# Sample pages two at a time on both halves of TensorE's output rows, and six instead of four down products as pairs

## The chip, the cores and the metric

One Trainium2 chip with its 8 cores. All cores run the same program on different data: each core owns one block of 128 prompt tokens and one sample row of 4 new tokens, and no core talks to another. The metric is the device time of the slowest core in microseconds.

## The reference, cut to what matters

One decoder layer, run for a prompt group (1024 tokens) and a sample group (8 rows of 4 new tokens with 1024 cached positions in 8 pages of 128). The parts that the change touches are the attention of the sample group over its cached pages, and the second feed-forward with the norm behind it.

```
x <- LN1(alpha*x + 0.5*SwiGLU_1(x))
h = x @ w_in  -> q, k, v, conv_in, gates
A = stick-breaking attention(q, k, v):
    z = q.k/sqrt(d) + b_sb[h];  log_keep = log_sigmoid(-z)
    after = reverse_cumsum(log_keep) - log_keep
    a = exp(log_sigmoid(z) + after);  o = a @ v
    (sample rows: k, v = cached pages followed by the 4 new tokens)
B = Conformer conv module(conv_in)
mix = (sigmoid(g_a)*(A @ w_proj_a) + sigmoid(g_b)*B) @ w_out
x <- LN2(alpha*x + mix)
x <- LN3(alpha*x + 0.5*SwiGLU_2(x)),   SwiGLU: (silu(x@gate) * (x@up)) @ w_down
```

Sizes: width 1024 (8 blocks of 128, `KB`), 16 heads of 64, feed-forward 2816 (22 blocks of 128, `FT`). Everything is float32.

## The kernel before, in words

Activations lie transposed (features on the 128 rows, tokens along the columns). Weights are read as 294 tiles of 128x1024 f32. Each is loaded by SyncE's queue into one of 3 (later 5) buffers `raw`, copied by ScalarE to a rounded part `wh` (line 411), and VectorE or GpSimd subtracts to get the remainder `wl` (line 416); `wh` and `wl` are rings of 4 (later 8) tiles. A product is then high x high + high x low + low x high. Semaphores written by hand order everything; each engine runs its own list.

**The slots.** After a first feed-forward over the near tokens (`xa`), the first feed-forward over the far tokens (`xb`, 640 columns as two halves of 320) runs in 44 slots; slots with an up tile issue 48 matmuls of 320 columns (line 460), and after every fourth slot stand two down tiles (line 777). All other work is hung into the slots, and each engine goes through the slots in the same order. The sample group is one such piece: `sample_pe`, `sample_act`, `sample_dve` and `sample_pool`.

- *Slots 20 to 23, scores.* `q_rows` holds the 4 new queries of all 16 heads as 64 columns. For two pages a slot, TensorE does 8 matmuls a page (line 1153; one for each block of 128 features; 64 output rows, 128 columns) into rows 0 to 63 of two PSUM banks. The page's count `s_scores` goes up with its last one. Page 0's eight are done before page 1's eight begin.
- *Loading of pages.* Three buffers `pg` (`ASLOTS`). GpSimd issues an indirect DMA for each page of keys (r = 0 to 7) and of values (r = 8 to 15) at line 1244, once the buffer's page before is used: for keys a wait on `s_scores`, for values on `sv_used`. Its other work in these slots is line 416.
- *Slots 24 to 26, the chain.* VectorE adds the bias (line 1219, two instructions of 64x512), GpSimd clips, ScalarE does exp and ln, VectorE max, scan and subtraction, ScalarE exp (line 1203). In slot 26 TensorE turns the result (line 1162), for which it waits for that exp.
- *Slots 27 to 31, values.* `sample_values_pe`: first the 4 new tokens (k = 0), then a page for each k = 1 to 8, two k a slot: two matmuls each (line 1188, 64 output rows, 512 columns) that add up in rows 0 to 63 of banks 4 and 5.
- *Slots 31 and 32.* ScalarE copies the two banks to `zs` (line 1213), TensorE turns them (line 1172), VectorE stores the result (line 1240), behind `lo_part` (line 540) in its list. From slot 32 on the near heads follow: TensorE multiplies `va_all` and `at_a` for the two heads of a pair (line 1280), the even head to output rows 0 to 63, the odd one to rows 64 to 127, one after the other for each of 3 blocks. For the far heads line 1685 does the same with 5 blocks.

**The second feed-forward** (`ff2_pe`, `ff2_act`, `ff2_dve`, 132 columns). Round j does the two up tiles of j + 2 (`own_linear`, lines 473 and 475) and the down tile of j. A product done "as a pair" takes two matmuls: `wh` against both parts of the operand (264 columns) and `wl` against the high part (132 columns); the two halves are added later by VectorE. Of the 8 output blocks of a down tile the first 4 are done as pairs (lines 1939 and 1941), the other 4 as three matmuls of 132 columns (line 1945). The eight share banks 4 to 7, where they add up over all 22 rounds. The up tiles use banks 0 to 3, two for even and two for odd j; up tile j waits for VectorE to have read that of j - 2 (`g_sum`, `u_sum`). VectorE's round: read the gate product (line 481), `wl` of one weight tile, read the up product (481), `wl`, gate times up (1999), `wl`, low part of the product (2003).

**The end.** VectorE adds blocks 4 to 7 to `acc2` (line 2008), sums the halves of blocks 0 to 3 (line 2010) and adds them (line 2013). TensorE takes the mean over all blocks: 8 matmuls (line 494), four after 2008 and four after 2013. Then centre, squares, variance (line 501), scaling and output. `keep_warm` are matmuls whose result nobody reads.

Of the kernel before, what the change touches and what calls it, by code (L numbers as in the profile page):

```python
# [203 lines left out]
def job_kept(job):  # L204
# [32 lines left out]
    "op_hi", "op_lo", "mask_in", "qs_zero", "qs_set", "s_new", "s_scores", "s_z", "s_capped", "s_e", "s_l", "s_sp",  # L237
    "s_scan", "s_log", "s_a", "s_turned", "s_at", "sv_used", "om_done", "so_out", "so_kept",
    "az_out", "az_done", "a_capped", "a_e", "a_l", "a_sp", "a_scan", "a_carry", "a_loga", "a_a", "a_turned", "a_at", "a_pair", "a_o",
# [11 lines left out]
def build(nc, A, O):  # L251
    with ExitStack() as top:
# [21 lines left out]
        ident = sb("ident", [P, P])  # L274
        smask, b_rows = sb("smask", [SROWS, DQ]), sb("b_rows", [SROWS, 1])
        lnp, bgate, bdw = sb("lnp", [P, 8, KB]), sb("bgate", [P, 2 * KB]), sb("bdw", [P, KB])
# [859 lines left out]
        def page_slot(r):  # L1136
            return r % ASLOTS

        def sample_pe(pe, s):
            if s == PAGE_SLOT + 1:  # L1140
# [24 lines left out]
            if VALUE_SLOT <= s < VALUE_SLOT + 5:  # L1165
                for k in (2 * (s - VALUE_SLOT), 2 * (s - VALUE_SLOT) + 1):
                    if k <= PAGES:
                        sample_values_pe(pe, k)
            if s == PAIR_SLOT:
                pe.wait_ge(S["om_done"], 2)  # L1170
# [5 lines left out]
        def sample_values_pe(pe, k):  # L1176

            rows = DQ if k == 0 else P
            if k == 0:
                pe.wait_ge(S["s_at"], 2)  # L1180
                v = v_new
            else:
                r = PAGES + k - 1
                pe.wait_ge(S[f"page_in{page_slot(r)}"], 16 * (r // ASLOTS + 1))
                v = pg[:, page_slot(r), :]
            block = PAGES if k == 0 else k - 1
# [28 lines left out]
        def sample_dve(dve, s):  # L1215
            if s == CHAIN_SLOT:
                dve.wait_ge(S["s_scores"], PAGES)
                for half in range(2):
                    dve.tensor_scalar(zs[:, 512 * half:512 * (half + 1)], ps[0:SROWS, 4 + half, :], b_rows[:, 0:1], None,
                                      ALU.add).then_inc(S["s_z"], 1)  # L1220
                dve.wait_ge(S["s_new"], 1)
                dve.scalar_tensor_tensor(out=zs[:, SEQ:KEYS], in0=ps[0:SROWS, 6, 2 * P:2 * P + DQ], scalar=b_rows[:, 0:1],
                                         in1=smask[:, :], op0=ALU.add, op1=ALU.add).then_inc(S["s_z"], 1)
            elif s == CHAIN_SLOT + 1:
# [7 lines left out]
                dve.tensor_tensor(es[:, :], zs[:, :], es[:, :], ALU.subtract).then_inc(S["s_log"], 1)  # L1232
            elif s == PAIR_SLOT:
                lo_part(dve, cyx, cy, 1)
# [684 lines left out]
        def ff2_pe(pe):  # L1919
            pe.wait_ge(S["ln_log"], 2)  # L1920

            def up(j):
                for k, sem in ((0, "g_sum"), (1, "u_sum")):
                    if j >= 2:
                        pe.wait_ge(S[sem], j - 1)
                    own_linear(pe, PLACE["f2", j, k], 2 * (j % 2) + k, lambda kb: x2[:, kb, :, :], NQ,
                               ("x2_lo", range(1, KB + 1)) if j == 0 and k == 0 else None)

            def down(j):
# [25 lines left out]
            keep_warm(pe, 2, 2)  # L1955
            ln_pe(pe, 2, acc2, 0, "y_sum", [3] * (KB // 2) + [1] * (KB // 2))
            keep_warm(pe, 1, 2)
            ln_pe_var(pe, 2, 1, lsq)
# [23 lines left out]
        def ff2_dve(dve):  # L1982
            for j in range(FT):
                if j >= 2:
                    dve.wait_ge(S["g_silu"], j - 1)
                dve.wait_ge(S["w_used"], used("f2", j, 0))
                both_halves(dve, hbuf[:, j % 2, :], 2 * (j % 2), NQ).then_inc(S["g_sum"], 1)
                n = W_FF2 + KB + 3 * j - 3
                lows_dve(dve, n + 1)
                if j >= 2:  # L1990
# [3 lines left out]
                h = hbuf[:, 2 + j % 2, :]  # L1994
                both_halves(dve, h, 2 * (j % 2) + 1, NQ).then_inc(S["u_sum"], 1)
                lows_dve(dve, n + 2)
# [9 lines left out]
            dve.wait_ge(S["acc2_done"], KB)  # L2006
            halves = [acc2[:, half, :] for half in HALVES]
            dve.scalar_tensor_tensor(out=halves[1], in0=halves[1], scalar=ALPHA, in1=ps[:, 4:8, 2 * NQ:3 * NQ],
                                     op0=ALU.mult, op1=ALU.add).then_inc(S["y_sum"], 1)
# [3 lines left out]
            dve.scalar_tensor_tensor(out=halves[0], in0=halves[0], scalar=ALPHA, in1=hbuf[:, 0:4, :],  # L2013
                                     op0=ALU.mult, op1=ALU.add).then_inc(S["y_sum"], 1)
# [185 lines left out]
```

## Time and profile before

| | us |
|---|---|
| time, median of 3 runs (lowest, highest) | 1388.78 (1387.62, 1476.88) |
| the profiled execution, its own time | 1388.56 |
| its span on core 0, the slowest (fastest core) | 1386.8 (1382.5) |
| TensorE matmuls busy | 1341.2 (97%) |
| VectorE, ScalarE, GpSimd busy | 759.1, 589.7, 345.1 |
| mean granted TensorE clock by core | 0.990 to 0.992 |

Busy is the time in which at least one instruction of the engine was under way. The chain of work that ended last is followed back from the last instruction; its shares by engine tell whose time the span is made of. A group of instructions has the mean duration of one, which for pipelined matmuls is longer than the distance from one to the next. An f32 matmul stands in the trace as two records, so the 16 matmuls of a slot's scores are "x32"; one on rounded operands (`wh`, `wl`) is one record.

### The profile page before, as it was taken

Reading aid. Unit: us, or ns where it says so; the run is one execution under the profiler, and the core shown is the slowest. Engines: PE = TensorE matmul, PEld = TensorE weight load, DVE = VectorE, ACT = ScalarE, POOL = GpSimd, SP = SyncE. Lnnn points to the kernel's source line nnn. Section 1 sums busy time; section 2 is a strip of 40 time slices with the busy share of each in tenths; the row PEclk is TensorE's granted clock in tenths of the full one; section 3 lists DMA queues with packets and bytes.
Section 4 is the critical chain, followed back from the end, with each engine's and each line's share of the span. In section 5 each row is a group of like instructions: output and inputs, shape, how many; then the busy total and the mean of one; then the engine's idle time right before and its main releaser. Section 6 shows DMA issues by size and latency. Waiting matters only on the chain.

```text
span 1386.8 us, 22484 instructions; the slowest of 8 cores (1382.5 to 1386.8 us)
## 1 busy us (share of the span) xinstructions
PE 1341.2 (97%) x9201; PEld 1289.2 (93%) x9201; DVE 759.1 (55%) x1259; ACT 589.7 (43%) x843; POOL 345.1 (25%) x174
## 2 busy tenths in 40 slices
PE   6999999999999999999999999999989999799997
PEld 6999999999999999999999879989888888789996
DVE  3232232235785858678414204697766655877773
ACT  5333433324543434434223213564464544455553
POOL 3555555555010020201335233232600000000000
PEclk9999999999999999999999999999999999899999
DMA  7543443422452534435643141221212122747880
GB/s 214 166 151 110 133 129 116 136 91 77 141 166 93 154 87 159 134 118 162 151 127 125 50 133 57 67 77 47 94 57 64 31 63 71 240 147 269 267 265 19
DMA packets 51998, 171.80 MB, mean 124 GB/s; under 512 B 7860, under 2 KB 10548, under 8 KB 51896
## 3 DMA queue, kind: packets, MB, share of 16 engines
q1 hardware_dynamic: 46528, 158.82, 36.9%
q0 software_dynamic: 2304, 8.39, 2.0%
q10 hardware_dynamic: 3064, 3.16, 1.1%
q8 instruction: 73, 1.20, 0.4%
q14 instruction: 29, 0.24, 0.1%
HBM read 167.92 MB, written 2.42 MB: 123 GB/s over the span
## 4 chain that ended last, share of the span: by engine, by line
PE 87%; DVE 8%; issue 2%; ACT 2%; DMA 1%; DVEq 0%; SPq 0%; ACTq 0%
PE ps L460 36%; PE ps L777 10%; PE ps L473 9%; PE ps L583 7%; PE ps L475 3%; PE ps L923 3%; PE ps L1619 3%; PE ps L1628 2%; PE ps L1945 2%; PE ps L1658 1%; PE ps L1188 1%; PE ps L1939 1%; PE ps L1153 1%; DVE wl L416 1%; PE ps L1423 1%
## 5 line engine op out<-in xcount | busy, mean ns | idle before, releaser
L416 POOL TENSOR_TENSOR wl<-raw,wh 128x1024 fp32r<-128x1024 f32 x123 | 298.6, 2442 | 580.7 <-ACT wh L411 580.4
L411 ACT CAST wh<-raw 128x1024 fp32r<-128x1024 f32 x236 | 244.0, 1046 | 385.9 <-PE ps L460 133.8
L460 PE MATMUL ps<-xb,wh 128*128 128x320 f32 x1408 | 267.2, 311 | 0.0
L460 PEld LDWEIGHTS ps<-xb,wh 128*128 128x128 f32 x1408 | 221.3, 189 | 4.8 <-issue 4.3
L460 PE MATMUL ps<-xa,wh 128*128 128x388 f32 x800 | 206.8, 340 | 0.0
L416 DVE TENSOR_TENSOR wl<-raw,wh 128x1024 fp32r<-128x1024 f32 x113 | 137.1, 1222 | 63.4 <-ACT wh L411 63.0
L460 PE MATMUL ps<-xb,wl 128*128 128x320 f32 x704 | 160.7, 309 | 0.0
L460 PEld LDWEIGHTS ps<-xa,wh 128*128 128x128 f32 x800 | 146.0, 188 | 0.0
L460 PE MATMUL ps<-xa,wl 128*128 128x388 f32 x400 | 135.9, 340 | 0.0
L854 DVE TENSOR_TENSOR acc_b<-acc_b,ps 128x640 f32<-128x640 f32 x80 | 65.6, 821 | 103.0 <-PE ps L777 103.0
L460 PEld LDWEIGHTS ps<-xb,wl 128*128 128x128 f32 x704 | 118.3, 189 | 0.0
L777 PE MATMUL ps<-ghb,wh 128*128 128x320 f32 x320 | 99.4, 311 | 0.5 <-DVE acc_b L854 0.5
L777 PE MATMUL ps<-ghb,wl 128*128 128x320 f32 x320 | 98.8, 309 | 0.0
L777 PE MATMUL ps<-glb,wh 128*128 128x320 f32 x320 | 98.8, 309 | 0.0
L649 DVE SCALAR_TENSOR_TENSOR tma<-tma,ps 128x388 f32<-128x388 f32 x22 | 12.3, 558 | 152.9 <-PE ps L460 147.6
L1008 DVE SCALAR_TENSOR_TENSOR taps<-glu,wdw,taps 128x162 f32<-128x162 f32 x224 | 83.6, 450 | 0.0
L473 PE MATMUL ps<-xa,wh 128*128 128x264 f32 (+1 forms) x320 | 79.2, 338 | 0.0
L460 PEld LDWEIGHTS ps<-xa,wl 128*128 128x128 f32 x400 | 75.1, 188 | 0.0
L835 DVE SCALAR_TENSOR_TENSOR tmb<-tmb,ps 128x640 f32<-128x640 f32 x22 | 18.0, 820 | 103.6 <-PE ps L460 103.5
L475 PE MATMUL ps<-xa,wl 128*128 128x132 f32 (+1 forms) x320 | 73.7, 230 | 0.0
L629 DVE TENSOR_TENSOR acc_a<-acc_a,ps 128x388 f32<-128x388 f32 x88 | 48.0, 557 | 30.9 <-PE ps L583 30.9
L777 PEld LDWEIGHTS ps<-ghb,wh 128*128 128x128 f32 x320 | 60.2, 188 | 2.7 <-issue 1.8
(286 smaller groups left out, 2804.8 us busy)
## 6 DMA issues: line engine op xcount, KB each, us to landing
raw<-in_w_tiles SPq DMA_DIRECT2D x262, 512.0 KB, 4.1
raw_more<-in_w_tiles SPq DMA_DIRECT2D x32, 512.0 KB, 5.1
acc_b<-in_xb_t SPq DMA_DIRECT2D x8, 320.0 KB, 4.4
acc_a<-in_xa_t SPq DMA_DIRECT2D x8, 194.0 KB, 7.9
x_scratch<-cy ACTq DMA_DIRECT2D x1, 528.0 KB, 2.7
out_k_t<-ka ACTq DMA_DIRECT2D x1, 528.0 KB, 10.5
x1o<-x_scratch ACTq DMA_DIRECT2D x1, 528.0 KB, 3.3
out_y_t<-x1o ACTq DMA_DIRECT2D x2, 264.0 KB, 2.1
```

Source lines behind the costliest of these rows:

```text
L411: act.copy(high(n), raw_tile(n)).then_inc(S["w_high"], 1)
L416: eng.tensor_tensor(low(n), raw_tile(n), high(n).bitcast(F32), ALU.subtract) \
L460: mm = pe.matmul(out, w(n, kb * P, (kb + 1) * P), x[:, part, kb, cols], start=(kb == 0 and k == 0), stop=(kb == KB - 1 and k == 2))
L473: pe.matmul(out.rearrange("p (h n) -> p h n", h=2), high(n, kb * P, (kb + 1) * P), both, start=(kb == 0), stop=False, skip_group_check=True)
L475: mm = pe.matmul(out[:, 0:width], low(n, kb * P, (kb + 1) * P), both[:, 0, :], start=False, stop=(kb == KB - 1), skip_group_check=True)
L583: mm = pe.matmul(ps[:, 4 + d % 4, 0:TA], w(n + k, d * P, (d + 1) * P), x[:, 2 * (g % 2) + k, :], start=(k == 0 and i == 0), stop=(k == 1 a ...
L629: dve.tensor_tensor(acc_a[:, d, :], acc_a[:, d, :], ps[:, 4 + d % 4, 0:TA], ALU.add) \
L777: mm = pe.matmul(ps[:, 2 * (d % 2) + c, 0:CH], w(n + k, d * P, (d + 1) * P), x[:, (2 * g + k) % 3, BOTH[c]], start=(k == 0 and i == 0), st ...
L854: dve.tensor_tensor(duo(acc_b[:, d, :]), duo(acc_b[:, d, :]), pset(d % 2), ALU.add) \
L923: mm = pe.matmul(ps[0:n, bank, 0:2 * P], xa[:, x, kb, cols], w(tile, off, off + 2 * P), start=(kb == 0 and k == 0), stop=(kb == KB - 1 and ...
L1008: dve.scalar_tensor_tensor(out=dst, in0=src, scalar=wdw[:, i, j:j + 1], in1=dst, op0=ALU.mult, op1=ALU.add).then_inc(S["tap_done"], 1)
L1619: mm = pe.matmul(ps[:, bank, 0:CH], w(tile, kb * P, (kb + 1) * P), xb[:, x, kb, BOTH[part]], start=(kb == 0 and k == 0), stop=(kb == KB - ...
```

## The change

Four edits, none of which changes what is loaded or when its load is issued in GpSimd's list.

1. **Scores.** The page pair of a slot is done together: for each of the 8 feature blocks the even page to output rows 0 to 63 of bank 4, then the odd page to rows 64 to 127 of bank 5 (`page_out`). TensorE waits for both pages first. In slot 24 VectorE takes the even pages from the lower rows and the odd ones from the upper rows; `b_rows` is there twice.
2. **Values.** The new tokens keep their two matmuls. The pages go in pairs, 4 pairs in slots 27 to 30: even pages add up in rows 0 to 63, odd ones in rows 64 to 127 of banks 4 and 5. Slot 31 has none. In slot 32 two added VectorE instructions (`om_sum`) sum the upper rows into `zs`, ahead of `lo_part`, and TensorE's turning waits for them.
3. **Down products.** Six output blocks as pairs, two as three matmuls, over banks 2 to 7. The up tiles have banks 0 and 1 only: up tile j waits for VectorE to have read that of j - 1.
4. **The end.** The first VectorE instruction has 2 blocks instead of 4, the sum of halves and the last one 6 instead of 4. Of the mean's 8 matmuls 2 stand ahead of the last of these and 6 behind it. The `keep_warm` matmuls write to banks 0 and 1.

```diff
+        def page_out(page):
+
+            h = page % 2
+            return ps[SROWS * h:SROWS * (h + 1), 4 + h, P * (page // 2):P * (page // 2 + 1)]
...
-                for page in (2 * (s - PAGE_SLOT), 2 * (s - PAGE_SLOT) + 1):
-                    slot = page_slot(page)
-                    pe.wait_ge(S[f"page_in{slot}"], 16 * (page // ASLOTS + 1))
-                    for e in range(KB):
-                        mm = pe.matmul(ps[0:SROWS, 4 + page // 4, P * (page % 4):P * (page % 4 + 1)],
-                                       q_rows[:, e * SROWS:(e + 1) * SROWS], pg[:, slot, e * P:(e + 1) * P],
-                                       start=(e == 0), stop=(e == KB - 1))
-                    mm.then_inc(S["s_scores"], 1)
+                first = 2 * (s - PAGE_SLOT)
+                for page in (first, first + 1):
+                    pe.wait_ge(S[f"page_in{page_slot(page)}"], 16 * (page // ASLOTS + 1))
+                for e in range(KB):
+                    for page in (first, first + 1):
+                        mm = pe.matmul(page_out(page), q_rows[:, e * SROWS:(e + 1) * SROWS],
+                                       pg[:, page_slot(page), e * P:(e + 1) * P], start=(e == 0), stop=(e == KB - 1))
+                        if e == KB - 1:
+                            mm.then_inc(S["s_scores"], 1)
...
+        def page_values_pe(pe, first):
+
+            for page in (first, first + 1):
+                r = PAGES + page
                 pe.wait_ge(S[f"page_in{page_slot(r)}"], 16 * (r // ASLOTS + 1))
...
             for n in range(2):
-                mm = pe.matmul(ps[0:SROWS, 4 + n, :], sat[0:rows, block, :], v[:, 512 * n:512 * (n + 1)],
-                               start=(k == 0), stop=(k == PAGES))
-            mm.then_inc(S["sv_used"], 1)
+                for page in (first, first + 1):
+                    h = page % 2
+                    mm = pe.matmul(ps[SROWS * h:SROWS * (h + 1), 4 + n, :], sat[:, page, :],
+                                   pg[:, page_slot(PAGES + page), 512 * n:512 * (n + 1)],
+                                   start=(page == 1), stop=(page >= PAGES - 2), skip_group_check=True)
+                    if n == 1:
+                        mm.then_inc(S["sv_used"], 1)
...
+                for h in range(2):
+                    dve.tensor_scalar(zs[0:SROWS, 0:SEQ].rearrange("p (i h k) -> p i h k", h=2, k=P)[:, :, h, :],
+                                      ps[SROWS * h:SROWS * (h + 1), 4 + h, :].rearrange("p (i k) -> p i k", k=P),
+                                      b_rows[SROWS * h:SROWS * (h + 1), 0:1], None, ALU.add).then_inc(S["s_z"], 1)
...
+                for n in range(2):
+                    dve.wait_ge(S["om_done"], n + 1)
+                    dve.tensor_tensor(zs[:, 512 * n:512 * (n + 1)], zs[:, 512 * n:512 * (n + 1)],
+                                      ps[SROWS:2 * SROWS, 4 + n, :], ALU.add).then_inc(S["om_sum"], 1)
                 lo_part(dve, cyx, cy, 1)
...
-                    if j >= 2:
-                        pe.wait_ge(S[sem], j - 1)
-                    own_linear(pe, PLACE["f2", j, k], 2 * (j % 2) + k, lambda kb: x2[:, kb, :, :], NQ,
+                    if j >= 1:
+                        pe.wait_ge(S[sem], j)
+                    own_linear(pe, PLACE["f2", j, k], k, lambda kb: x2[:, kb, :, :], NQ,
...
-                    bank = 4 + d % 4
-                    if d < 4:
+                    bank = 2 + d % 6
+                    if d < 6:
...
-            dve.tensor_reduce(hbuf[:, 0:4, :], ps[:, 4:8, 0:2 * NQ].rearrange("p d (h n) -> p d n h", h=2),
+            dve.tensor_reduce(hbuf[:, 0:6, :], ps[:, 2:8, 0:2 * NQ].rearrange("p d (h n) -> p d n h", h=2),
```

What stands in TensorE's list in slot 21 (`pg` are the page buffers, `qsb` the queries; the waits are named by their counts). Before:

```order
L1143 MATMUL ps<-ka,qsb 64x4 x7
L1153 MATMUL ps<-pg,qsb 64x128 [waits page_in2]
L1153 MATMUL ps<-pg,qsb 64x128 x7
L1153 MATMUL ps<-pg,qsb 64x128 [waits page_in0]
L1153 MATMUL ps<-pg,qsb 64x128 x7
L460 MATMUL ps<-xb,wh 128x320 [waits w_low_pool,acc_b,silu_done]
```

The same place of the changed kernel:

```order
L1103 MATMUL ps<-csq,avg 128x132 x3
L1148 MATMUL ps<-ka,qsb 64x4 [waits ln_cent]
L1148 MATMUL ps<-ka,qsb 64x4 x7
L1159 MATMUL ps<-pg,qsb 64x128 [waits page_in0,page_in2]
L1159 MATMUL ps<-pg,qsb 64x128 x15
L460 MATMUL ps<-xb,wh 128x320 [waits w_low_pool,acc_b,silu_done]
```

There are 16 matmuls before and now; the wait for the second page moved ahead of the first page's eight.

VectorE's list at the start of slot 32 (`zs` is the sum of the values, `cyx` the split operand of the conv branch, `cy` the result; - before, + now):

```order
 L854 TENSOR_TENSOR acc_b<-acc_b,ps 128x640 [waits acc_b,w_used]
 L841 TENSOR_TENSOR glb<-tmb,ghb 128x640 [waits prod_done,prod_hi]
+L1250 TENSOR_TENSOR zs<-zs,ps 64x512 [waits om_done] x2
 L540 TENSOR_TENSOR cyx<-cy,cyx 128x8x132 [waits op_hi]
-L1240 COPY cy<-ps 64x8x4 [waits op_lo,so_out]
-L1240 COPY cy<-ps 64x8x4
-L1346 SCALAR_TENSOR_TENSOR za<-ps,b_rep,mask 128x384 [waits az_out,mask_in]
```

One row is added, two instructions; those behind it keep their order under new line numbers.

TensorE's last round of the second feed-forward, from its last pair on (`hx` is the split hidden block, `wh_more` and `wl_more` the weight tile's parts). Before:

```order
L1939 MATMUL ps<-hx,wh_more 128x264
L1941 MATMUL ps<-hx,wl_more 128x132
L1945 MATMUL ps<-hx,wh_more 128x132 x2
L1945 MATMUL ps<-hx,wl_more 128x132
L1945 MATMUL ps<-hx,wh_more 128x132 x2
L1945 MATMUL ps<-hx,wl_more 128x132
L1945 MATMUL ps<-hx,wh_more 128x132 x2
L1945 MATMUL ps<-hx,wl_more 128x132
L1945 MATMUL ps<-hx,wh_more 128x132 x2
L1945 MATMUL ps<-hx,wl_more 128x132
L1808 MATMUL ps<-wdw,avg 128x240 x2
```

The last three pairs and the rest of the changed kernel:

```order
L1957 MATMUL ps<-hx,wh_more 128x264
L1959 MATMUL ps<-hx,wl_more 128x132
L1957 MATMUL ps<-hx,wh_more 128x264
L1959 MATMUL ps<-hx,wl_more 128x132
L1957 MATMUL ps<-hx,wh_more 128x264
L1959 MATMUL ps<-hx,wl_more 128x132
L1963 MATMUL ps<-hx,wh_more 128x132 x2
L1963 MATMUL ps<-hx,wl_more 128x132
L1963 MATMUL ps<-hx,wh_more 128x132 x2
L1963 MATMUL ps<-hx,wl_more 128x132
L1826 MATMUL ps<-wdw,avg 128x240 x2
```

Two of the four sets of three became sets of two, in each of the 22 rounds: 44 matmuls fewer, with the same number of columns in all.

## Rows read from the trace of the kernel before

**Rows 1.** The page: the span, and the chain that ended last by engine
```profile
span 1386.8 us, 22484 instructions; the slowest of 8 cores (1382.5 to 1386.8 us)
...
PE 87%; DVE 8%; issue 2%; ACT 2%; DMA 1%; DVEq 0%; SPq 0%; ACTq 0%
```

**Rows 2.** Stretches: start:end, length; busy PE, PEld, DVE, ACT, POOL; PEclk, DMA, GB/s
```profile
690.00:730.00 40.00, 40.00 (x308) 38.87 (x307) 4.55 (x5) 13.01 (x21) 17.37 (x12) 1.00 0.43 134
...
1310.00:1320.00 10.00, 10.00 (x89) 10.00 (x88) 7.30 (x12) 5.74 (x9) 0.00 (x0) 1.00 0.82 243
```

**Rows 3.** TensorE's timeline, slot 21: start, length, engine, line, operands, xrecords
```profile
700.71 3.69 PE L1153 MATMUL ps<-pg,qsb 128*64 128x128 f32 x32
704.33 0.86 PE L460 MATMUL ps<-xb,wh 128*128 128x320 f32 x4
```

**Rows 4.** TensorE's timeline, a pair of near heads and a pair of far heads
```profile
881.71 0.88 PE L1280 MATMUL ps<-at_a,va_all 128*64 128x128 f32 x12
882.52 0.92 PE L1290 MATMUL ps<-ka,qt 64*128 64x384 f32 x4
...
1163.66 1.31 PE L1685 MATMUL ps<-at_lo,vb_all 128*64 128x128 f32 x20
```

**Rows 5.** Line 1153 in slot 21: ns min/median/max of one weight load, first and last start
```profile
L1153 PEld LDWEIGHTS ps<-pg,qsb x32: 137/137/138, 700.7 to 704.0; 128*64 128x64 f32 x32
L1153 PE MATMUL ps<-pg,qsb x32: 272/273/303, 700.7 to 704.1; 128*64 128x128 f32 x32
```

**Rows 6.** TensorE's timeline, slots 28 and 29
```profile
798.70 3.65 PE L1188 MATMUL ps<-pg,sat 128*64 128x512 f32 x8
802.28 0.86 PE L460 MATMUL ps<-xb,wh 128*128 128x320 f32 x4
...
809.52 3.65 PE L1188 MATMUL ps<-pg,sat 128*64 128x512 f32 x8
```

**Rows 7.** Line 1244, issue to landing: the first 3, an issue, the 13 others
```profile
DMA to landing us min/median/max: 11.6/13.5/14.8
...
702.93 0.95 POOL L1244 DMA_INDIRECT pg<-in_cache_k,rows_i  x1 [7.60 <-PE ps L1153]
...
DMA to landing us min/median/max: 4.0/4.9/5.6
```

**Rows 8.** VectorE's timeline, slots 24 and 32; and TensorE's wait at line 1162
```profile
742.85 1.40 DVE L1219 TENSOR_SCALAR zs<-ps,b_rows 64x512 f32<-64x512 f32 x2
...
856.32 0.41 DVE L1240 COPY cy<-ps 64x32 f32<-64x32 f32 x2 [3.98 <-PE ps L1172]
...
PE ps L1162 <- ACT es L1203: 1.8, 1, 1.8
```

**Rows 9.** TensorE in the second feed-forward: end of gate tile 2; a down tile
```profile
1247.95 0.33 PE L473 MATMUL ps<-x,wh 128*128 128x264 f32 x1
...
1298.02 0.34 PE L1939 MATMUL ps<-hx,wh 128*128 128x264 f32 x1
...
1298.95 0.39 PE L1945 MATMUL ps<-hx,wh 128*128 128x132 f32 x2
...
1300.29 0.33 PE L473 MATMUL ps<-x,wh 128*128 128x264 f32 x1
```

**Rows 10.** VectorE reading the gate products, rounds 2, 9 and 18
```profile
1249.30 0.43 DVE L481 TENSOR_REDUCE hbuf<-ps 128x132 f32<-128x264 f32 x1
...
1290.68 0.43 DVE L481 TENSOR_REDUCE hbuf<-ps 128x132 f32<-128x264 f32 x1
...
1344.91 0.43 DVE L481 TENSOR_REDUCE hbuf<-ps 128x132 f32<-128x264 f32 x1
```

**Rows 11.** Timeline of VectorE and TensorE behind the last down tile
```profile
1371.30 0.70 DVE L2008 SCALAR_TENSOR_TENSOR acc<-acc,ps 128x528 f32<-128x528 f32 x1 [5.30 <-PE ps L1945]
1371.92 1.25 DVE L2010 TENSOR_REDUCE hbuf<-ps 128x528 f32<-128x1056 f32 x1
...
1373.21 0.71 DVE L2013 SCALAR_TENSOR_TENSOR acc<-acc,hbuf 128x528 f32<-128x528 f32 x1
...
1373.97 1.17 PE L494 MATMUL ps<-acc,avg 128*128 128x132 f32 x8 [0.74 <-DVE acc L2013]
```

More of the change, by code:

```diff
@@ L1165, in sample_pe @@
             if VALUE_SLOT <= s < VALUE_SLOT + 5:
-                for k in (2 * (s - VALUE_SLOT), 2 * (s - VALUE_SLOT) + 1):
-                    if k <= PAGES:
-                        sample_values_pe(pe, k)
+                if s == VALUE_SLOT:
+                    new_values_pe(pe)
+                if s < VALUE_SLOT + PAGES // 2:
+                    page_values_pe(pe, 2 * (s - VALUE_SLOT))
             if s == PAIR_SLOT:
-                pe.wait_ge(S["om_done"], 2)
+                pe.wait_ge(S["om_sum"], 2)
                 for m in range(KB):
@@ L1174, in sample_pe, with new_values_pe @@
                 mm.then_inc(S["so_out"], 1)
[L1176 to L1183, printed above, removed]
+        def new_values_pe(pe):
+            pe.wait_ge(S["s_at"], 2)
+            for n in range(2):
+                mm = pe.matmul(ps[0:SROWS, 4 + n, :], sat[0:DQ, PAGES, :], v_new[:, 512 * n:512 * (n + 1)],
+                               start=True, stop=False, skip_group_check=True)
+            mm.then_inc(S["sv_used"], 1)
+        def page_values_pe(pe, first):
+            for page in (first, first + 1):
+                r = PAGES + page
                 pe.wait_ge(S[f"page_in{page_slot(r)}"], 16 * (r // ASLOTS + 1))
-                v = pg[:, page_slot(r), :]
-            block = PAGES if k == 0 else k - 1
             for n in range(2):
-                mm = pe.matmul(ps[0:SROWS, 4 + n, :], sat[0:rows, block, :], v[:, 512 * n:512 * (n + 1)],
-                               start=(k == 0), stop=(k == PAGES))
-            mm.then_inc(S["sv_used"], 1)
+                for page in (first, first + 1):
[4 more added lines that the diff above has]
+                    if n == 1:
+                        mm.then_inc(S["sv_used"], 1)
         def sample_act(act, s):
@@ L1217, in sample_dve @@
                 dve.wait_ge(S["s_scores"], PAGES)
-                for half in range(2):
-                    dve.tensor_scalar(zs[:, 512 * half:512 * (half + 1)], ps[0:SROWS, 4 + half, :], b_rows[:, 0:1], None,
-                                      ALU.add).then_inc(S["s_z"], 1)
+                for h in range(2):
+                    dve.tensor_scalar(zs[0:SROWS, 0:SEQ].rearrange("p (i h k) -> p i h k", h=2, k=P)[:, :, h, :],
+                                      ps[SROWS * h:SROWS * (h + 1), 4 + h, :].rearrange("p (i k) -> p i k", k=P),
+                                      b_rows[SROWS * h:SROWS * (h + 1), 0:1], None, ALU.add).then_inc(S["s_z"], 1)
                 dve.wait_ge(S["s_new"], 1)
-                dve.scalar_tensor_tensor(out=zs[:, SEQ:KEYS], in0=ps[0:SROWS, 6, 2 * P:2 * P + DQ], scalar=b_rows[:, 0:1],
+                dve.scalar_tensor_tensor(out=zs[:, SEQ:KEYS], in0=ps[0:SROWS, 6, 2 * P:2 * P + DQ], scalar=b_rows[0:SROWS, 0:1],
                                          in1=smask[:, :], op0=ALU.add, op1=ALU.add).then_inc(S["s_z"], 1)
@@ L1233, in sample_dve @@
             elif s == PAIR_SLOT:
+                for n in range(2):
+                    dve.wait_ge(S["om_done"], n + 1)
+                    dve.tensor_tensor(zs[:, 512 * n:512 * (n + 1)], zs[:, 512 * n:512 * (n + 1)],
+                                      ps[SROWS:2 * SROWS, 4 + n, :], ALU.add).then_inc(S["om_sum"], 1)
                 lo_part(dve, cyx, cy, 1)
@@ L1954, in ff2_pe @@
                 down(j)
-            keep_warm(pe, 2, 2)
-            ln_pe(pe, 2, acc2, 0, "y_sum", [3] * (KB // 2) + [1] * (KB // 2))
-            keep_warm(pe, 1, 2)
+            keep_warm(pe, 2, 0)
+            ln_pe(pe, 2, acc2, 0, "y_sum", [3] * 6 + [1] * 2)
+            keep_warm(pe, 1, 1)
             ln_pe_var(pe, 2, 1, lsq)
@@ L2006, in ff2_dve @@
             dve.wait_ge(S["acc2_done"], KB)
-            halves = [acc2[:, half, :] for half in HALVES]
-            dve.scalar_tensor_tensor(out=halves[1], in0=halves[1], scalar=ALPHA, in1=ps[:, 4:8, 2 * NQ:3 * NQ],
+            dve.scalar_tensor_tensor(out=acc2[:, 6:8, :], in0=acc2[:, 6:8, :], scalar=ALPHA, in1=ps[:, 2:4, 2 * NQ:3 * NQ],
                                      op0=ALU.mult, op1=ALU.add).then_inc(S["y_sum"], 1)
-            dve.tensor_reduce(hbuf[:, 0:4, :], ps[:, 4:8, 0:2 * NQ].rearrange("p d (h n) -> p d n h", h=2),
+            dve.tensor_reduce(hbuf[:, 0:6, :], ps[:, 2:8, 0:2 * NQ].rearrange("p d (h n) -> p d n h", h=2),
                               mybir.AxisListType.X, ALU.add).then_inc(S["y_sum"], 1)
             dve.wait_ge(S["y_sum"], 2)
-            dve.scalar_tensor_tensor(out=halves[0], in0=halves[0], scalar=ALPHA, in1=hbuf[:, 0:4, :],
+            dve.scalar_tensor_tensor(out=acc2[:, 0:6, :], in0=acc2[:, 0:6, :], scalar=ALPHA, in1=hbuf[:, 0:6, :],
                                      op0=ALU.mult, op1=ALU.add).then_inc(S["y_sum"], 1)
@@ L2162 @@
     shared["b_heads"] = np.ascontiguousarray(np.broadcast_to(x["b_sb"].reshape(1, H), (P, H)))
-    shared["b_rows"] = np.ascontiguousarray(np.repeat(x["b_sb"].reshape(H), DQ).reshape(SROWS, 1))
+    shared["b_rows"] = np.ascontiguousarray(np.tile(np.repeat(x["b_sb"].reshape(H), DQ), 2).reshape(2 * SROWS, 1))
     blocks = feature_major(x["x_prompt"][0]).reshape(P, KB, NB, P)
```

8 lines of the change are left out of this document (4 added, 4 removed).

## The prediction

> **What bounds the kernel now.** I read the page first, for the chain that ended last: 87% of it is TensorE, in a span of 1386.8 us [rows 1]. Then the stretches in which the edits lie. From 690 to 730 us (scores) TensorE's matmuls fill 40.00 of 40.00 us while VectorE has 4.55, ScalarE 13.01 and GpSimd 17.37; in the second feed-forward they fill 10.00 of 10.00, with VectorE at 7.30 and the DMA engines at 0.82 [rows 2]. So a microsecond that TensorE saves in the sample slots is saved at the end, unless one of its operands comes late. In the second feed-forward the other engines have less room, and each must be followed. Last I read timelines for the distances between matmuls, which are what a stage costs; the duration of one, with its pipeline, is longer.
>
> **Scores.** The 32 records of a slot take from 700.71 to the next matmul at 704.33, 3.62 us [rows 3]. Without the last record's length of 0.273 us [rows 5], the distance from record to record is (3.69 - 0.273) / 31 = 0.110 us. The near heads are matmuls of the very same form (128 rows contracted, 64 output rows, 128 columns, f32) that already alternate between the two halves of the output rows: (0.88 - 0.273) / 11 = 0.055 us, and the far heads (1.31 - 0.273) / 19 = 0.055 us [rows 4]. That is half: two matmuls on the two halves run at the same time. The near group as a whole takes 882.52 - 881.71 = 0.81 us, of which 12 x 0.055 = 0.66 are this distance and 0.15 is for entering and leaving. A slot's scores then take 32 x 0.055 + 0.15 = 1.91 us and save 1.7; four slots save **6.8**. Bounds: at the near group's whole rate, 0.81 / 12 = 0.0675 us a record, a slot takes 2.16 and all save 5.8; with nothing lost at the edges (half of 3.62) they save 7.2.
>
> Against this stands that both halves need weights loaded over the same 128 rows. In the rows a load takes 0.137 us, yet records follow each other at 0.110 us [rows 5], and at 0.055 us in alternation [rows 4]; loads do run under other matmuls. The Trainium skill ("TensorE: Matmul & The Clock Gate", Part 3, The mechanism) says that a weight load overlaps with matmuls under way only when its row group is another one. By that rule the pairs here, which share the rows, would win nothing; by the rows they halve. I go by the rows, and the rule's outcome is a rival below.
>
> **Values.** Four matmuls (8 records) take 802.28 - 798.70 = 3.58 us [rows 6]. The 8 pages are four such groups, 14.3 us; the new tokens' two matmuls stay. No row shows 512 columns in alternation. The columns are what takes the time (0.44 us from record to record, four times that of 128 columns), so I take the half, 1.79, and 0.1 for the edges: 1.9, which saves 1.68 x 4 = **6.7**. Bounds: with the near group's whole ratio (0.0675 / 0.110 = 0.61) 5.6; with exactly half 7.2.
>
> **Do the pages come in time?** The pair now starts when both pages have landed, and both buffers come free at its end. GpSimd's list is unchanged, but of its two loads in a slot the first no longer waits in slots 28 and 29: its count is reached one slot earlier, since each slot has used up one page more. The second of the pair needed next is then the first to be issued after the pair. It was issued 702.93 - (700.71 + 1.81) = 0.41 us after the page that it waits for was done [rows 3, 7], and the loads from 689 us on landed 4.0 to 5.6 us after issue [rows 7]: at most 6.0 us after the pair. From the end of one group to the next TensorE works 809.52 - 802.28 = 7.24 us on the up tile [rows 6], in slots 21 and 22 somewhat longer. Cost 0, with 1.2 us of margin; this cover is thin, and gone it costs what landing exceeds 6.8 us by, in each of five slots.
>
> **Slot 24.** VectorE's two instructions keep their size (1.40 us for both [rows 8]), read the upper rows once and write with gaps. TensorE does wait for this chain, 1.8 us at line 1162 [rows 8], so any change there is paid in full. No row has the new form; I take 0 and, for the upper bound, the double: 1.4 us. **Slot 32.** The two adds of 64x512 cost about the same 1.4 us. Behind them in VectorE's list wait `lo_part`, line 1240 and the near scores. VectorE sat idle for 3.98 us before line 1240, waiting for TensorE [rows 8]; this idle time takes the 1.4 us. ScalarE's copies, on which they wait, are done in slot 31. Cost 0; 1.4 without that cover.
>
> **Down products.** Four pairs take 1298.95 - 1298.02 = 0.93 us, 0.233 each; four sets of three 1300.29 - 1298.95 = 1.34, 0.335 each [rows 9]. Two blocks in 22 rounds change form: 44 x 0.102 = 4.5 us. Can the others follow? TensorE's round becomes 6.03 - 0.20 = 5.82 us. VectorE's reading of the gate products came every (1290.68 - 1249.30) / 7 = 5.91 us up to round 9, and every (1344.91 - 1290.68) / 9 = 6.03 us behind it [rows 10]. So it first ran on its own at 5.91 and caught up, then went at TensorE's pace. With TensorE at 5.82 it falls back by 0.09 us a round. Its lag is 1249.30 - 1247.95 = 1.35 us in round 2 [rows 9, 10], and would be 1.35 + 19 x 0.09 = 3.1 in round 21. What this may reach is set by the new bank rule: the next gate tile starts one up tile (8 pairs, 1.87) and one down tile (2.07) later, 3.94 us, by which the reading of 0.43 must be done; the limit is 3.5. It just holds, so I take **4.4**; if VectorE sets the pace throughout, 22 x (6.03 - 5.91) = 2.6; bounds 2.6 and 4.5.
>
> **The end.** Nothing hides this. VectorE now takes 1373.92 - 1371.30 = 2.62 us for its three instructions [rows 11]. The first halves (0.70 to 0.40), the sum of halves grows by half (1.25 to 1.80; its slope from 0.43 at 264 elements [rows 10] to 1.25 at 1056 is 1.035 ns), the last likewise (0.71 to 1.00): with the same overlap 3.15, so +0.5. Behind it stand 6 instead of 4 mean matmuls, at 1.17 us for four [rows 11] another +0.5. Together **-1.0** (0.6 to 1.4).
>
> **Sum.** 6.8 + 6.7 + 4.4 - 1.0 = 16.9 us. Off the profiled execution's own time of 1388.56, which is 0.2 below the median, that gives 1371.7 us, 1.2% less.
>
> **The rivals.**
> *Nothing gained by alternation on this form.* For it: the rule above, and that no row has 512 columns. Against: two lines with 0.055 us [rows 4]. Then only the down products count: 4.4 - 1.0 = 3.4, 1385.2 us.
> *VectorE sets the pace of the second feed-forward.* For it: 5.91 against 5.82 and one pair of banks less. Against: the lag stays under its limit by 0.4 us. It gives 2.6 instead of 4.4: 1373.5 us.
> *Pages land late; the other side.* Place: the wait for both pages ahead of slots 21, 22, 23, 29 and 30. For it: the first three loads took 11.6 to 14.8 us [rows 7]. Price at 14.8: 0.41 + 14.8 - 7.2 = 8.0 us a slot, 40 in all, 1411.7 us. It decides from a landing of 10.2 us on (3.4 us a slot eat the 16.9), and makes the kernel 2% slower from 15.7 us on. Against: 13 loads in these very slots stayed at or under 5.6, beside the same weight loads.
>
> **How the numbers follow.** The forecast has 0.80, the first rival 0.07, the second 0.06, late pages 0.03, and 0.04 is left for what I don't see. All low bounds together save 5.8 + 5.6 + 2.6 - 1.4 - 1.4 = 11.2, which is 1377.4; all high ones 7.2 + 7.2 + 4.5 - 0.6 = 18.3, which is 1370.3, less 0.6 for the scatter of the undisturbed runs. So the range is 1369.5 to 1377.5; it holds the second rival and leaves the others out. About 2% is what a measurement of this kernel can tell from no change, 27.8 us here. No sum of the terms reaches that: 0.02 for faster, 0.03 for slower (late pages, and something unseen), 0.95 within.
>
> **What would show it.** In the profile after: 1.9 us instead of 3.6 from a slot's first score record to the next up tile, and the same for slots 28 to 30; no values in slot 31; no wait of TensorE on a page's DMA; line 1162's wait still near 1.8; rounds of 5.8 us, and no wait of TensorE on line 481; a down tile of 2.07 us; 1.0 us more from the last down product to the centring. It is wrong if record distances stay at 0.11 and 0.44 us, if a page's DMA ends a wait of TensorE, or if rounds are 5.9 us.

## The result, and the profile after

The profiled execution of the changed kernel took 1371.62 us (predicted 1371.7), the two others without a disturbance 1370.69 and 1372.71; the ratio to before is 0.9882 [0.986, 0.9904]. The kernel is 1.2% faster: clear of its interval, and within the 2% that were called "same". (In two more runs one die was slowed down, 1445.94 and 1521.22 us, so the plain median says nothing.)

The page, for [rows 1]:

```profile
span 1369.8 us, 22407 instructions; the slowest of 8 cores (1364.1 to 1369.8 us)
...
PE 86%; DVE 9%; issue 2%; ACT 2%; DMA 1%; DVEq 0%; SPq 0%; ACTq 0%
```

TensorE's timeline on core 3, the slowest, for [rows 3, 6]: start, length, engine, line, operands, records.

```profile
708.30 1.97 PE L1159 MATMUL ps<-pg,qsb 128*64 128x128 f32 x32
710.20 0.86 PE L460 MATMUL ps<-xb,wh 128*128 128x320 f32 x4
...
800.66 1.94 PE L1199 MATMUL ps<-pg,sat 128*64 128x512 f32 x8
802.53 0.85 PE L460 MATMUL ps<-xb,wh 128*128 128x320 f32 x4
...
809.76 1.94 PE L1199 MATMUL ps<-pg,sat 128*64 128x512 f32 x8
```

A slot's scores now take 710.20 - 708.30 = 1.90 us instead of 3.62, two pages' values 802.53 - 800.66 = 1.87 instead of 3.58.

Where the time went is read best by stages, from the starts of TensorE's instructions; each number is the median over the eight cores, in us:

| stage | before | after | predicted |
|---|---|---|---|
| first scores (slot 20) to the turning in slot 26 | 76.3 | 69.3 | -6.8 |
| from there to the turning in slot 32 | 88.6 | 81.4 | -6.7 |
| from there to the far logits | 175.6 | 175.6 | 0 |
| far logits to the first down product | 219.6 | 218.1 | 0 |
| 22 rounds of the second feed-forward | 121.2 | 116.7 | -4.4 |
| last down product to the last output row block | 12.8 | 14.3 | +1.0 |

The fourth stage, which the change does not touch, takes a core either 217.6 to 218.8 or 219.5 to 221.0 us: the longer time on five of eight cores before, on none after. This recurs in part. In the four profiles with all sample matmuls on one half of the output rows (before and three below) 17 of 30 cores took the longer time (two disturbed cores of one left out); in the seven with scores and values fully paired 7 of 56 did. So the 1.5 us is not all scatter; what it hangs on was not looked into. The last stage isn't one value: 13.8 to 13.9 us on cores 0, 1, 4 and 5, 14.8 on core 7, 16.0 to 16.3 on cores 2, 3 and 6, against 12.8 on all eight before.

TensorE's waits: total, times, longest. No line has a page's DMA as releaser, the turning in slot 26 (now line 1168) waits 1.8 us as before [rows 8], and no line waits for a gate or up sum in `hbuf`.

```profile
PE ps L494 <- DVE acc L2030: 1.9, 1, 1.9
...
PE ps L1168 <- ACT es L1216: 1.8, 1, 1.8
```

VectorE's and TensorE's timeline near the end of the rounds, for [rows 9, 10], with VectorE's reading of a gate tile of 14 rounds earlier:

```profile
1257.42 0.42 DVE L481 TENSOR_REDUCE hbuf<-ps 128x132 f32<-128x264 f32 x1
...
1279.69 1.23 DVE L416 TENSOR_TENSOR wl_more<-raw,wh_more 128x1024 fp32r<-128x1024 f32 x1 [1.32 <-ACT wh_more L411]
...
1338.85 0.34 PE L1957 MATMUL ps<-hx,wh 128*128 128x264 f32 x1
...
1340.09 0.42 DVE L481 TENSOR_REDUCE hbuf<-ps 128x132 f32<-128x264 f32 x1
...
1340.92 0.34 PE L473 MATMUL ps<-x,wh 128*128 128x264 f32 x1
```

The down tile takes 1340.92 - 1338.85 = 2.07 us. VectorE's round is (1340.09 - 1257.42) / 14 = 5.905 us, TensorE's 6.03 - (121.2 - 116.7) / 22 = 5.82, and the last reading ends 1340.92 - 1340.51 = 0.41 us before TensorE needs the bank. This round is not VectorE's work alone: in each one it sits idle for 1.32 us ahead of line 416, until ScalarE, which first waits for VectorE's product of gate and up, has made the copy of the weight tile (line 411). It is the two engines' loop that takes 5.9 us.

The end, for [rows 11]:

```profile
1351.09 0.43 DVE L2025 SCALAR_TENSOR_TENSOR acc<-acc,ps 128x264 f32<-128x264 f32 x1 [4.69 <-PE ps L1963]
1351.44 1.80 DVE L2027 TENSOR_REDUCE hbuf<-ps 128x792 f32<-128x1584 f32 x1
1351.75 0.61 PE L494 MATMUL ps<-acc,avg 128*128 128x132 f32 x4
1353.27 0.98 DVE L2030 SCALAR_TENSOR_TENSOR acc<-acc,hbuf 128x792 f32<-128x792 f32 x1
1354.31 2.05 PE L494 MATMUL ps<-acc,avg 128*128 128x132 f32 x12 [1.95 <-DVE acc L2030]
...
1357.89 3.89 PE L501 MATMUL ps<-lsq,avg 128*128 128x132 f32 x16 [0.74 <-ACT lsq L521]
```

VectorE's three take 1354.25 - 1351.09 = 3.16 us instead of 2.62. TensorE's pause grew from 0.74 to 1.95 us, and the variance matmuls, the same 16 records as before, take 3.89 us. On core 0 of before they took:

```profile
1376.68 2.07 PE L501 MATMUL ps<-lsq,avg 128*128 128x132 f32 x16 [1.14 <-ACT lsq L521]
```

The stretch 1356 to 1359 on two cores of the changed kernel (columns as in [rows 2]) tells why: core 3 has 0.50 of the clock, 1.2 GHz, and core 5 the full 2.4.

```profile
core 3: us, PE busy (x) PEld busy (x) DVE busy (x) ACT busy (x) POOL busy (x), PEclk, DMA share, GB/s
1356.00:1359.00 3.00, 2.26 (x9) 1.59 (x9) 1.32 (x2) 1.78 (x3) 0.00 (x0) 0.50 0.00 0
...
core 5: us, PE busy (x) PEld busy (x) DVE busy (x) ACT busy (x) POOL busy (x), PEclk, DMA share, GB/s
1356.00:1359.00 3.00, 2.07 (x16) 1.87 (x16) 0.00 (x0) 2.72 (x4) 0.00 (x0) 1.00 0.00 0
```

### The profile page after: what moved, and what is told of

The parts are those of the page before. It is cut to its first block, busy times and chain, and to the rows that moved or that the text cites. A ratio compares the mean times of both kernels' runs of the same rounds, so it can differ in the third digit from the quotient of the medians.

```text
span 1369.8 us, 22407 instructions; the slowest of 8 cores (1364.1 to 1369.8 us)
## 1 busy us (share of the span) xinstructions
PE 1323.2 (97%) x9157; PEld 1276.2 (93%) x9157; DVE 757.8 (55%) x1261; ACT 589.1 (43%) x843; POOL 344.9 (25%) x174
## 3 DMA queue, kind: packets, MB, share of 16 engines
q10 hardware_dynamic: 3064, 3.16, 0.8%
## 4 chain that ended last, share of the span: by engine, by line
PE 86%; DVE 9%; issue 2%; ACT 2%; DMA 1%; DVEq 0%; SPq 0%; ACTq 0%
PE ps L460 36%; PE ps L777 10%; PE ps L473 9%; PE ps L583 7%; PE ps L475 3%; PE ps L923 3%; PE ps L1637 3%; PE ps L1646 2%; PE ps L1957 2%; PE ps L1676 1%; PE ps L1963 1%; DVE wl L416 1%; PE ps L1441 1%; DVE eb L1783 1%; DMA raw<-in_w_tiles 1%
```

## The experiments

The theory is that of the prediction: alternation halves the pairs of 64 output rows, the down products save 0.2 us a round, and the end costs about 1 us, to which the trace has added the clock. Edits are shown against the changed kernel, unless it is said otherwise.

**The two halves of the change.** The first kernel has edits 1 and 2 only: its second feed-forward and end are those of before. Of its diff, the mean's order:

```diff
-            ln_pe(pe, 2, acc2, 0, "y_sum", [3] * 6 + [1] * 2)
+            ln_pe(pe, 2, acc2, 0, "y_sum", [3] * (KB // 2) + [1] * (KB // 2))
```

> Edits 1 and 2 alone (pages in pairs on both halves of the output rows); the second feed-forward and the end are those of before. Theory (the terms add up): 6.8 + 6.7 = 13.5 us less than before, ratio 0.990, about 1375; a slot's scores take 1.9 instead of 3.6 us, and the clock at the end stays up, as in before. Rival (part of the gain is given back behind the sample stage): under 10 us, and the stretch from slot 32 to the second feed-forward longer than before.

Measured: 1374.82 us, 0.9899 [0.9878, 0.9919]. Stages 69.3, 81.4, 175.6, 218.5, 121.2, and 12.8 us at the end on all eight cores: the first two gains are whole, and the rounds and the end stay as they were.

The second is the kernel before with edits 3 and 4 only: scores and values stay page by page on the lower rows. A part of its edit against the kernel before:

```diff
-                    bank = 4 + d % 4
-                    if d < 4:
+                    bank = 2 + d % 6
+                    if d < 6:
...
```

> Edits 3 and 4 alone (six of eight down products as pairs, up tiles in two banks); the sample stage is that of before. Theory: the 22 rounds take 4.5 us less; behind the last down product 1.0 us more, and on the cores where TensorE's granted clock falls in that pause some 3 us more. The slowest core decides, so 1 to 3.5 us less than before in all, ratio 0.9975 to 0.999. Rival (the clock at the end in the changed kernel has nothing to do with edit 4): no core over 14 us from the last down product to the last line 532, and 3.5 us less in all.

Measured: 1385.75 us, 0.9975 [0.9963, 0.9987]. The rounds take 116.7 us; the end 13.8 to 13.9 us on four cores and 16.2 to 16.3 on the four others. The rows of its slowest core are like those above:

```profile
1367.84 2.13 PE L494 MATMUL ps<-acc,avg 128*128 128x132 f32 x12 [1.95 <-DVE acc L2012]
...
1371.51 3.89 PE L501 MATMUL ps<-lsq,avg 128*128 128x132 f32 x16 [0.74 <-ACT lsq L521]
```

So the slow ends come with edits 3 and 4, not with the earlier start of the sample work. The bank rule of edit 3 by itself, below, leaves the end at 12.8 us on all eight cores.

**Is it the halves, or the order?** First the halves stay but each page's matmuls run together, its 8 blocks (16 records) in a row, and so do its two value matmuls:

```diff
-                for e in range(KB):
-                    for page in (first, first + 1):
+                for page in (first, first + 1):
+                    for e in range(KB):
...
-            for n in range(2):
-                for page in (first, first + 1):
+            for page in (first, first + 1):
+                for n in range(2):
```

> The changed kernel, but within a pair of pages all matmuls of the even page stand ahead of all of the odd page, still each on its half of the output rows. Theory (two neighbouring matmuls on different halves run at once, so it is the alternation that pays): the distances are those of before, 0.11 and 0.44 us a record, a slot takes 3.6 us, and the kernel is about 12.5 to 13.5 us slower than the changed one, near 1384. Rival (the half alone, or waiting for both pages at once, makes them shorter): near 1371.6.

Measured: 1377.43 us, 0.9917 [0.9897, 0.9936]. This was a miss.

```profile
700.58 3.31 PE L1159 MATMUL ps<-pg,qsb 128*64 128x128 f32 x32
...
797.47 1.94 PE L1199 MATMUL ps<-pg,sat 128*64 128x512 f32 x8
```

The scores lose most of their gain (score stage 74.7 us), as they should. The values keep all of it: a page has only two value matmuls, and the four of a pair start within 1.3 us (797.5, 797.9, 798.4, 798.8, two records each), so the other half was worked on beside the first without any alternation in the program. TensorE does look ahead, by few matmuls.

The stage of the values still takes 83.0 us instead of 81.4, on all eight cores. Its matmuls are not the reason but the clock behind the turning in slot 26, here on core 0 (columns as in [rows 2]); more of this below.

```profile
760.00:770.00 10.00, 8.23 (x50) 7.77 (x49) 1.97 (x3) 4.55 (x6) 0.00 (x0) 0.83 0.08 32
```

Then the order stays and the halves go: both pages of a pair write rows 0 to 63.

```diff
-            return ps[SROWS * h:SROWS * (h + 1), 4 + h, P * (page // 2):P * (page // 2 + 1)]
+            return ps[0:SROWS, 4 + h, P * (page // 2):P * (page // 2 + 1)]
...
```

> The changed kernel, with the same alternation of pages, but both pages of a pair on output rows 0 to 63 (scores in banks 4 and 5, values added in the same rows; the two added VectorE instructions of slot 32 fall away). Theory (the halves are needed): 0.11 and 0.44 us a record, 12.5 to 13.5 us slower than the changed kernel, near 1384, like the kernel with the halves in turn. Rival (alternating banks or weights is what pays): near 1371.6.

Measured: 1385.83 us, 0.9979 [0.9968, 0.999], with the groups of before:

```profile
700.69 3.69 PE L1159 MATMUL ps<-pg,qsb 128*64 128x128 f32 x32
...
798.89 3.65 PE L1199 MATMUL ps<-pg,sat 128*64 128x512 f32 x8
```

The two halves are what saves; the order only has to offer them close together. In this kernel the stage of the values takes 88.3 us, 0.3 less than before: so much comes from the regrouping of the pages in slots 27 to 31, without the halves. How close is measured by scores in runs of four and of two matmuls on a half; the edit for four (for two it has 2, `range(8)` and `range(2)` in place of 4, `range(4)` and `range(4)`):

```diff
-                for e in range(KB):
-                    for page in (first, first + 1):
+                for page, e in [(first + k % 2, 4 * (k // 2) + i) for k in range(4) for i in range(4)]:
+                    if True:
```

> The changed kernel with the scores' matmuls in runs: four of the even page, four of the odd, twice. With halves in turn (runs of eight) a slot's 32 records took 3.31 instead of 3.69 us, 0.38 less at its one border, while the values in turn (runs of two matmuls) took half as if alternated. Theory (TensorE starts up to four records, two matmuls, of the other half ahead of what is queued, at each border): three borders save 1.1 us, a slot's group 2.5 to 2.6 us. Rival (only full alternation or very short runs pay): above 3.0.

> The changed kernel with the scores' matmuls in runs of two of each page. Theory (up to two matmuls are taken ahead): a slot's group takes 1.95 to 2.0 us like full alternation, and the stage from the first score to the turning 69.3 us. Rival (the values in turn were halved because of their 512 columns, not of the short runs): 2.3 us or more.

Measured, one time each: 1374.88 us with runs of four, 1370.46 with runs of two. The groups, runs of four first:

```profile
699.66 2.55 PE L1159 MATMUL ps<-pg,qsb 128*64 128x128 f32 x32
```

```profile
708.52 2.02 PE L1159 MATMUL ps<-pg,qsb 128*64 128x128 f32 x32
```

Runs of 8, 4, 2 and 1 matmuls give 3.31, 2.55, 2.02 and 1.97 us, the same half throughout 3.69. Runs of 8 change the half once and save 3.69 - 3.31 = 0.38 us, runs of 4 three times and save 1.14, 0.38 for each: at 0.22 us a matmul, each change lets some 1.7 matmuls go beside the others. With runs of two nearly everything is paired. Of the 4.4 us between the two times the score stage holds 2.2 (71.7 and 69.5 us); with runs of four seven of eight cores also took 82.9 us in the next stage instead of 81.4, from the clock behind the turning again.

**How thin is the cover of the pages?** Six GpSimd instructions ahead of five page loads put those loads off:

```diff
+                    pause(pool, r in (3, 5, 7))
...
+                    pause(pool, r in (13, 15))
```

> The changed kernel with a pause of six small GpSimd instructions (about 4 us) ahead of each page load that is issued first behind a pair and needed by the next one (slots 20 to 22, 28 and 29). Theory (the cover is 1.2 us in slots 23, 29 and 30, about 2 and 3 in 22 and 21): TensorE waits for a page's DMA in front of up to five pairs, some 3 us each where the up tile alone lies between, 9 to 12 us in all, near 1382. Rival (pages have far more room than the sum says, as the pauses run beside other waits): under 3 us more.

Measured: 1390.21 us, 1.0008 [0.9997, 1.0019], 17.5 us more than the changed kernel by the ratios. The delay came out at 5.39 us, not 4, and the loss went beyond the 9 to 12 us expected. On core 5, the slowest, the waits are there:

```profile
PE ps L1160 <- DMA pg<-in_cache_k,rows_i: 6.9, 3, 3.3
PE ps L1200 <- DMA pg<-in_cache_v,rows_i: 6.1, 2, 3.5
```

They add up to 13.0 us, but the first two stages of that core are 11.4 and 11.8 us longer, 23.2 together. The rest is the clock: 0.88 of it was granted in the 42 us around the late key pages and 0.93 over both stages, which are 174 us long, and a group of scores behind a wait takes nearly double.

```profile
698.00:740.00 42.00, 35.24 (x267) 34.04 (x268) 7.74 (x8) 9.98 (x17) 26.15 (x23) 0.88 0.48 150
...
686.60:860.60 174.00, 159.18 (x1071) 147.34 (x1070) 44.54 (x47) 41.20 (x53) 88.22 (x63) 0.93 0.31 95
```

```profile
725.65 3.68 PE L1160 MATMUL ps<-pg,qsb 128*64 128x128 f32 x32 [3.34 <-DMA pg<-in_cache_k,rows_i]
```

The rival of late pages is therefore real as a mechanism, and dearer than it was priced; the changed kernel stays clear of it.

**The bank rule and VectorE's room.** The kernel before, with nothing but the up tiles' banks and waits of edit 3:

```diff
-                    if j >= 2:
-                        pe.wait_ge(S[sem], j - 1)
+                    if j >= 1:
+                        pe.wait_ge(S[sem], j)
...
```

> The kernel before with the bank rule of edit 3 alone: up tiles in banks 0 and 1, each waiting for VectorE to have read that of the round before; down products as before. Theory (the rule is free while VectorE's lag is under 3.5 us): the 22 rounds take 121.2 us as before. Rival (the rule costs something, which the pairs had to make good): longer by more than 0.3 us.

Measured: its 22 rounds take 121.15 us on every core, as before, so the rule by itself is free. Its single time, 1398.95 us, is no measure of it: cores 6 and 7 spent about 229 us in the untouched stage ahead of the second feed-forward, with 0.81 of the clock granted from 971 to 1129 us, and the other six spanned 1383.1 to 1384.2 us.

In the changed kernel, one more VectorE copy of 128x132 a round:

```diff
+                dve.tensor_copy(sig_a[:, 0, :], sig_a[:, 1, :])
```

> The changed kernel with one more copy of 128x132 in each VectorE round of the second feed-forward (about 0.2 us; its result is not used). Theory (VectorE's own round is 5.90 us and its lag ends at 3.1 of the 3.5 us allowed): its round becomes 6.1 us, the lag reaches the limit after 8 rounds, TensorE then waits on the reading of the products and the 22 rounds take 3 to 4 us more than 116.7. Rival (there is room left): 116.7 us.

Measured: 1371.07 us once; the 22 rounds take 118.9 us instead of 116.7. The copy costs 0.14 us, so VectorE's round is (1286.58 - 1262.42) / 4 = 6.04, and TensorE's gate tile starts right behind VectorE's reading:

```profile
1262.42 0.43 DVE L481 TENSOR_REDUCE hbuf<-ps 128x132 f32<-128x264 f32 x1
...
1286.58 0.43 DVE L481 TENSOR_REDUCE hbuf<-ps 128x132 f32<-128x264 f32 x1
...
1328.89 0.42 DVE L481 TENSOR_REDUCE hbuf<-ps 128x132 f32<-128x264 f32 x1
...
1329.37 0.40 PE L473 MATMUL ps<-x,wh 128*128 128x264 f32 x1
```

The limit is where the prediction had it: from a lag of 1.35 us, 0.22 a round uses up the room to 3.5 in some ten rounds, and the other ten cost 0.22 each, 2.2 us. I had expected 3 to 4, from a round of 6.1, and missed.

**The clock at the end.** `keep_warm` fills TensorE's pauses, with six matmuls instead of two ahead of the mean and three instead of one ahead of the variance (both at once, so that the share of each is not told):

```diff
-            keep_warm(pe, 2, 0)
+            keep_warm(pe, 6, 0)
...
-            keep_warm(pe, 1, 1)
+            keep_warm(pe, 3, 1)
```

> The changed kernel with more idle-time matmuls at the end: 6 instead of 2 ahead of the mean, 3 instead of 1 ahead of the variance (0.4 us each). Theory (TensorE's pause of 1.95 us, which edit 4 made out of 0.74 us, lets the granted clock fall on some cores; the variance then takes 3.9 instead of 2.1 us): every core takes 13.8 to 14.0 us from the last down product to the last line 532, where the changed kernel had 13.8 on five cores and 14.8 to 16.3 on three; about 1.5 to 2.5 us less on the slowest core, ratio to before 0.986 to 0.988. Rival (it falls for another reason, or the added matmuls delay the mean): cores at 16 us remain, or all are above 14.

Measured: 0.9874 [0.9852, 0.9896], lowest 1368.97 us; the end is 13.8 to 13.9 us on all eight cores. On core 6:

```profile
1353.71 1.62 PE L494 MATMUL ps<-acc,avg 128*128 128x132 f32 x12 [0.33 <-DVE acc L2030]
...
1356.87 2.07 PE L501 MATMUL ps<-lsq,avg 128*128 128x132 f32 x16 [0.33 <-ACT lsq L521]
```

To see whether this was luck, the changed kernel and this one once more, on one chip:

> The changed kernel once more, for the cores' clocks at the end. Theory (the longer pause lets the clock fall by chance of its timing, so on other cores each run): some of the eight cores again take 14.8 to 16.3 us from the last down product to the last line 532, but not the same ones; the rest 13.8.

> The kernel with more idle-time matmuls at the end once more, beside the changed one on the same chip: 13.8 us on all eight cores again, and 1 to 2.5 us less on the slowest core than the changed kernel.

Measured: the changed kernel 0.9895 [0.9824, 0.9966], lowest 1370.45, its end 13.8 us on cores 1, 2 and 4, 14.7 to 16.3 on the five others; the filled one 0.9852 [0.9808, 0.9896], lowest 1369.02, and 13.8 to 13.9 on all eight. The stage is settled: 16 of 16 cores without the fall, where 9 of 16 had it, and 33 of 72 in all nine profiles that have edits 3 and 4 without the filling. In the whole time the gain of about 1 to 2 us lies within the intervals, also because another core can be the slowest; it is shown for the stage alone.

**The same fall elsewhere.** Core 3 of the changed kernel takes 82.9 us to the turning in slot 32, where its neighbours take 81.4. Its TensorE waits 1.77 us at line 1168, and the up tile behind it is slow (4 records of an up tile took 0.75 us just before):

```profile
757.06 0.71 PE L1168 MATMUL ps<-ident,es 64*128 64x64 f32 x8 [1.77 <-ACT es L1216]
757.60 0.22 PE L1170 MATMUL ps<-ident,es 64*4 64x64 f32 x1
757.75 1.23 PE L460 MATMUL ps<-xb,wh 128*128 128x320 f32 x4
```

From 755 to 765 us that core has 0.80 and 0.86 of the clock, the seven others 1.00. The trace of before shows the same on its core 0, whose stage is 90.1 us instead of 88.6:

```profile
764.23 0.85 PE L1162 MATMUL ps<-ident,es 64*128 64x64 f32 x8 [1.77 <-ACT es L1203]
764.87 0.31 PE L1164 MATMUL ps<-ident,es 64*4 64x64 f32 x1
765.12 1.43 PE L460 MATMUL ps<-xb,wh 128*128 128x320 f32 x4
```

The pause at this place is 1.77 us on every core of every profile. In thirteen profiles (all but the one with late pages, whose waits hide it) the fall came on 23 of 104 cores, each time with 1.5 us more in the stage. It is not spread evenly: two cores of before, one with edits 1 and 2 alone, one in each of the two profiles of the changed kernel, three in the second of its filled version and none in six profiles, but all eight cores with the halves in turn and seven of eight with runs of four. So the length of the pause alone does not decide. These last two kernels, each profiled once, differ from the changed one only in the order of the sample matmuls, and so in what TensorE did ahead of the pause and when; whether that counts, and which of it, no run here tells.

## Why the prediction was right, and where it missed

- **Scores**: 7.0 us against 6.8; distances of 0.055 us carried over from the head pairs [rows 4]. The Trainium skill ("TensorE: Matmul & The Clock Gate", Part 3, The mechanism) lets a weight load overlap only with matmuls of another row group; these pairs share all 128 rows, and the group took 1.97 us on two halves against 3.69 on one, so here the trace decides against that rule, and the first rival with it.
- **Values**: 7.2 against 6.7, at the high bound. A group takes 1.87 us instead of the 1.9 assumed, which makes 4 x 1.71 = 6.8; the other 0.3 comes from the regrouping, as the kernel with both pages on the lower rows shows (88.3 us against 88.6). The prediction took the 8 pages for four groups of 3.58 us; pages 0 and 7 stood alone. 512 columns pair as well as 128.
- **Page landing**: free, with no wait on a page. Loads put off by 5.4 us were waited for 1.8 to 3.5 us each, so there is a cover of about 2 to 3.6 us, somewhat more than the 1.2 stated. Its price was set too low: 13.0 us of waits cost 23.2, since the clock falls behind them.
- **Slots 24 and 32**: both free; line 1168 waits 1.8 us as before.
- **Down products**: 4.5 against 4.4. VectorE's round is 5.905 us (5.91 predicted), its last reading leaves 0.41 us (0.4 predicted), and the extra copy shows that the limit binds where it was put. The second rival was 0.4 us away. One reading was off: the prediction says that VectorE ran on its own at 5.91, but in the changed kernel 1.32 us of each round is its wait for ScalarE.
- **The end** is the step that missed: +1.0 with a bound of 1.4. On cores with a full clock it is 13.8 - 12.8 = 1.0 exactly. But the pause of TensorE grew to 1.95 us, by 0.54 from VectorE's longer three and the rest from the mean's smaller first part; on about half of the cores the clock fell to its lower level behind it, and the end cost 1.8 to 3.5 us there. The step counted VectorE's and TensorE's added work and took durations at full clock for granted. The row that should have warned me was there: the slow up tile behind the pause of 1.77 us on core 0, shown above.
- **The sum** was 16.9 us, and the two profiled executions differ by 1388.56 - 1371.62 = 16.9; by steps it holds less well. From the slowest core of before (0) to that of after (3) the first score matmul starts 0.7 us earlier, the stages change by -6.5, -7.2, +0.1, -1.5, -4.4 and +3.2, 17.0 in all. So the end took 2.2 us more than foreseen there, and 2.1 us from stages that the change does not touch gave it back. So the hit to 0.1 us is in part luck. (The low bound of the range left out the 1.4 us that slot 32 was said to cost without its cover; nothing hung on it.)

## What to carry to other kernels

Matmuls with 64 output rows are worth pairing on the two halves of the output rows, even where both read all 128 rows of operands, as long as no more than two in a row go to the same half. Where TensorE becomes faster, work out the follower's round with its waits in it, its lag and the limit that the bank rule gives: here 0.41 us of room decided between 4.5 and 2.6. Cost a longer pause of TensorE not only by its length but by what runs behind it at half clock, and fill it with matmuls that nobody reads if it grows beyond what the trace shows to be harmless (0.74 and 1.14 us here; 1.77 was harmless in some kernels and cost all eight cores in another).

## What the runs showed of the hardware

- TensorE works on queued matmuls of the other output half ahead of their turn, by about two (runs of 8, 4, 2 and 1: 3.31, 2.55, 2.02, 1.97 us; one half only: 3.69). Two value matmuls a page were enough to pair fully.
- Pauses of 0.74 and 1.14 us cost no core its clock in three profiles (24 cores) that have them at the end; one of 1.77 us cost 23 of 104 cores 1.5 us each, between none and all eight of a kernel; one of 1.95 us in two profiles of the changed kernel 9 of 16 cores 0.8 to 2.5 us. Why some cores and kernels and not others, these runs do not tell.
- Six f32 GpSimd operations of 128x248 took 5.39 us, 0.9 each, where I had planned for 0.7.
